# Projecting the scan's first channel group and its step sizes inside the attention before it

### What does this kernel compute?

```python
def mixer(h, ...):
    proj = jnp.einsum('bld,de->ble', h, w_in)
    q, k, v, z, xbc, dt_raw, gates = jnp.split(proj, cuts, axis=-1)
    ...                                        # dilated attention in three groups, new_kv
    xpad = jnp.concatenate([conv_state.astype(xbc.dtype), xbc], axis=1)
    conv = conv_b
    for j in range(CONV_W):
        conv = conv + xpad[:, j:j + l] * conv_w[j]
    xc = jax.nn.silu(conv)
    xs, Bm, Cm = jnp.split(xc, [D_INNER, D_INNER + SSD_GROUPS * D_STATE], axis=-1)
    dt = jax.nn.softplus(dt_raw.astype(jnp.float32) + dt_bias.astype(jnp.float32))
    y, h_last = ssd_scan(xs5, dt, A, Bm, Cm, h0, math.gcd(l, SSD_CHUNK))
    ...                                        # gate, norm, output projections
def trunk(x, ...):
    mo, kv, nc, ns = mixer(rmsnorm(x, norm_mix[i]), ...)
    x = x + mo
    x = x + peer(rmsnorm(x, norm_ffn[i]), ...)   # 16 experts of 16384 for each of 8 heads
    ...
```

### Which lines change?

Group 0's four units are issued in the third attention group, one for each head quarter, after the next quarter's scores. ScalarE copies them to `pad_first`, `x_first`, the place of the scan's `xpad`. The step projection goes to `bank[7]`: token tiles 0 and 1 between the samples' scores and their probabilities, tiles 2, 3 and the samples' part between the two turns of merged rows. The scan's block starts with semaphores set as if both were done, projects units 0 and 1 of group 1, then the small step matmuls, then units 2 and 3; ScalarE's copies follow that order.

```diff
@@ -374,6 +374,8 @@
         self.attT_flat = [mem[:, 8584 + 1056 * i:9640 + 1056 * i] for i in range(2)]
         self.slot = [mem[:, 10696 + 4096 * i:10696 + 4096 * (i + 1)] for i in range(2)]
         self.sum8 = mem[:, 8520:8528]
+        self.x_first = mem[:, 8528:8560].rearrange("p (c b) -> p c b", c=4)
+        self.pad_first = mem[:, 26120:27156].rearrange("p (c t) -> p c t", c=4)
         self.phase = 18888
         self.end = 53200
         self.q_s = mem[0:8, 48592:50128].rearrange("p (g n) -> p g n", g=3)
@@ -518,7 +520,7 @@
             eng.dma_start(merge_in[n].rearrange("p g h c -> p g (h c)"),
                           sh.head_out[:, row:row + P, :].rearrange("g p c -> p g c")).then_inc(a["merge_in"], 16)
 
-    def scalar(act, beside, between=None):
+    def scalar(act, beside, between=None, last_group=None):
 
         def tables():
             table = ins["rope_table"].rearrange("p (n c) -> p n c", c=128)
@@ -617,6 +619,8 @@
             for v in range(4):
                 if g < 2:
                     keep_v(g + 1, attention_items(p, v))
+                elif last_group is not None:
+                    last_group(v)
                 if 4 * g + v >= 2:
                     act.wait_ge(a["out_ready"], 4 * g + v - 1)
                 for w in range(wide(g, v // 2)):
@@ -758,7 +762,7 @@
             merge(n)
         beside(13)
 
-    def tensor(pe, beside, between=None, fill=None):
+    def tensor(pe, beside, between=None, fill=None, last_group=None, between_turns=None):
 
         def token_columns(k, g, t):
 
@@ -857,6 +863,8 @@
         for n in range(2):
             pe.wait_ge(a["merge_rows"], n + 1)
             turn(("att", n), lambda cc: rope_a[:, P * cc:P * cc + P])
+            if n == 0 and between_turns is not None:
+                between_turns()
         beside(13)
         pe.wait_ge(a["turn_free"], len(turns))
         pe.wait_ge(a["out_kept"], 12)
@@ -1009,11 +1017,12 @@
         return probabilities
 
     def tensor(pe):
+        steps_of = lambda tiles: step_products(sh, pe, a, tiles)
 
         def outputs():
             for i in range(3):
 
-                pe.wait_ge(a[f"proj_free{i}"], 9)
+                pe.wait_ge(a[f"proj_free{i}"], 9 if i == 2 else 11)
             pe.wait_ge(a["key_cols"], 24)
             pe.wait_ge(a["new_ready"], 3)
             for g in range(3):
@@ -1023,6 +1032,7 @@
                 last = nc.tensor.matmul(bank[0][0:64, 320 + g:321 + g], new_spread[:, g], m.c(C_ONES, 1, 8),
                                         start=True, stop=True)
             last.then_inc(a["sample_score"], 1)
+            steps_of((0, 1))
             pe.wait_ge(a["probs"], 1)
             for g in range(3):
                 k = SAMPLE_KEYS[g]
@@ -1070,6 +1080,21 @@
     return loads, scalar, vector, tensor
 
 
+def step_products(sh, pe, a, tiles):
+
+    nc, m, bank = sh.nc, sh.m, sh.bank
+    w_dt = m.at(W_DT_AT, 256)
+    pe.wait_ge(sh.s["w_dt_in"], 16)
+    pe.wait_ge(a["out_kept"], 12)
+    for n in tiles:
+        rows, cols = (slice(0, 32), slice(0, N_S)) if n == 4 else (slice(0, P), slice(N_S + P * n, N_S + P * n + P))
+        for k in range(8):
+            lhs, rhs = m.hT[:, k, cols], w_dt[:, 32 * k:32 * k + 32]
+            if n == 4:
+                lhs, rhs = rhs, lhs
+            nc.tensor.matmul(bank[7][rows, 32 * n:32 * n + (N_S if n == 4 else 32)], lhs, rhs, start=(k == 0), stop=(k == 7))
+
+
 def first_attention(sh):
 
     nc, ins, m, bank, s = sh.nc, sh.ins, sh.m, sh.bank, sh.s
@@ -1132,7 +1157,15 @@
                 act.wait_ge(a["inverse"], i + 1)
                 nc.scalar.activation(stat[:, 16 + 3 * i:19 + 2 * i], stat[:, 8 + 3 * i:11 + 2 * i],
                                      ACT.Sqrt).then_inc(a["roots"], 1)
-            scalar_part(act, lambda mark: None, sample_scalar(act))
+
+            def pad(t):
+                act.wait_ge(a["proj_ready"], 28 + t)
+                nc.scalar.copy(m.pad_first[:, t, 3:3 + HALF], bank[t % 2][:, N_S:WX])
+                nc.scalar.copy(m.x_first[:, t], bank[t % 2][:, 0:N_S]).then_inc(a[f"proj_free{t % 2}"], 1)
+
+            scalar_part(act, lambda mark: None, sample_scalar(act), pad)
+            act.wait_ge(a["proj_free0"], 11)
+            act.wait_ge(a["proj_free1"], 11)
 
         @block.vector
         def _(dve):
@@ -1195,7 +1228,19 @@
             turn_rows(0)
             pe.wait_ge(a["columns"], 2 * 3)
             pe.wait_ge(a["sum_ready"], 1)
-            tensor_part(pe, sample_tensor(pe), lambda: turn_rows(1))
+
+            def scan_unit(t):
+                w = m.slot[1]
+                if t == 0:
+                    pe.wait_ge(s["ring_in1"], 16 * 5)
+                pe.wait_ge(a[f"proj_free{t % 2}"], 9 + t // 2)
+                for k in range(8):
+                    last = nc.tensor.matmul(bank[t % 2][:, 0:WX], w[:, 512 * k + P * t:512 * k + P * t + P],
+                                            m.hT[:, k, 0:WX], start=(k == 0), stop=(k == 7))
+                last.then_inc(a["proj_ready"], 1)
+
+            tensor_part(pe, sample_tensor(pe), lambda: turn_rows(1), last_group=scan_unit,
+                        between_turns=lambda: step_products(sh, pe, a, (2, 3, 4)))
 
 
 def mixer_and_peer(sh):
@@ -1539,6 +1584,10 @@
         @block.scalar
         def _(act):
 
+            act.sem_inc(a["proj_free0"], 2)
+            act.sem_inc(a["proj_free1"], 2)
+            act.sem_inc(a["pad_ready"], 1)
+            nc.scalar.copy(conv_tail[:, 0:4], xpad[0][:, :, HALF:HALF + 3]).then_inc(a["tails"], 1)
             act.wait_ge(a["dt_steps"], 1)
             nc.scalar.activation(soft_b, soft_b, ACT.Exp, scale=-1.0).then_inc(a["dt_b"], 1)
             nc.scalar.activation(exp_a[:, 0:32], m.head_rows[:, 32:64], ACT.Exp)
@@ -1680,15 +1729,15 @@
 
             def ssd(p):
                 if p == 0:
-                    for t in range(4):
-                        pad(p, 0, t)
+                    pad(p, 1, 0)
+                    pad(p, 1, 1)
                     act.wait_ge(a["dt_steps"], 4)
                     nc.scalar.activation(from_start, from_start, ACT.Exp)
                     nc.scalar.activation(to_end, to_end, ACT.Exp)
                     nc.scalar.activation(chunk_decay, chunk_decay, ACT.Exp).then_inc(a["dt_b"], 1)
                     tap(p, 0)
                     silu(p, 0)
-                    for t in range(4):
+                    for t in range(2, 4):
                         pad(p, 1, t)
                 else:
                     act.wait_ge(a["x_spilled"], 16 * 4)
@@ -1993,9 +2042,9 @@
             link(nc.vector.memset(soft_a, 0.0))
             dve.wait_ge(a["conv_in"], 16)
             dve.wait_ge(a["dt_products"], 1)
-            nc.vector.tensor_tensor(by_head(soft_a[:, 0:128]), by_head(bank[5][:, 0:128]),
+            nc.vector.tensor_tensor(by_head(soft_a[:, 0:128]), by_head(bank[7][:, 0:128]),
                                     m.head_rows[:, 0:32].unsqueeze(1).to_broadcast([P, 4, 32]), ALU.add)
-            link(nc.vector.tensor_scalar(soft_a[0:32, 128:136], bank[6][0:32, 0:8], m.head_cols[:, 0:1], None, ALU.add))
+            link(nc.vector.tensor_scalar(soft_a[0:32, 128:136], bank[7][0:32, 128:136], m.head_cols[:, 0:1], None, ALU.add))
             link(nc.vector.tensor_scalar(soft_b, soft_a, -1.0, None, ALU.mult))
             nc.vector.tensor_tensor(soft_b, soft_b, soft_a, ALU.max).then_inc(a["dt_steps"], 1)
             dve.wait_ge(a["dt_b"], 2)
@@ -2019,7 +2068,7 @@
                 if g:
                     dve.wait_ge(a["conv_rows"], g)
                 nc.vector.tensor_copy(window[:, :, :, 0:3], conv_state[:, 4 * g:4 * g + 4])
-                nc.vector.tensor_copy(window[:, :, :, 3], x_new[g % 2]).then_inc(a["window_ready"], 1)
+                nc.vector.tensor_copy(window[:, :, :, 3], x_new[g % 2] if g else m.x_first).then_inc(a["window_ready"], 1)
                 dve.wait_ge(a["window_ready"], g + 1)
 
             def conv(p, g):
@@ -2567,15 +2616,8 @@
 
         @block.tensor
         def _(pe):
-            pe.wait_ge(s["w_dt_in"], 16)
-            for n in range(4):
-                for k in range(8):
-                    nc.tensor.matmul(bank[5][:, 32 * n:32 * n + 32], m.hT[:, k, N_S + P * n:N_S + P * n + P],
-                                     w_dt[:, 32 * k:32 * k + 32], start=(k == 0), stop=(k == 7))
-            for k in range(8):
-                last = nc.tensor.matmul(bank[6][0:32, 0:8], w_dt[:, 32 * k:32 * k + 32], m.hT[:, k, 0:N_S],
-                                        start=(k == 0), stop=(k == 7))
-            last.then_inc(a["dt_products"], 1)
+            pe.sem_inc(a["dt_products"], 1)
+            pe.sem_inc(a["proj_ready"], 4)
 
             def next_unit(key, u):
 
@@ -2679,8 +2721,8 @@
 
             def ssd(p):
                 if p == 0:
-                    for t in range(4):
-                        project(p, "x", 0, t)
+                    for t in range(2):
+                        project(p, "x", 1, t)
```

### What does the profiler show before the change?

One profiled execution on the slowest core, in us unless ns is written; L12 is line 12 of the kernel. 1 busy time (PEld: TensorE's weight loads), 2 busy tenths in 40 slices (PEclk: granted clock), 3 DMA queues, 4 the chain that ended last, 5 costly groups with the idle time before them and its releaser, 6 DMA issues.

```text
span 2663.1 us, 24259 instructions
## 1 busy us (share of the span) xinstructions
PE 1904.8 (72%) x8506; PEld 1144.7 (43%) x8506; DVE 1472.6 (55%) x3330; ACT 485.5 (18%) x1292; POOL 1183.7 (44%) x1179
## 2 busy tenths in 40 slices
PE   7998899979989997778886777996113135433776
PEld 3444677758756555656543545564001001100212
DVE  3434267771128777787878554032699976653001
ACT  1223155542011122233221200011000100001011
POOL 1102011110006445342767756456366677777672
PEclk9988699989999997788897888998556556766788
DMA  5545345544439877764999999999999999999994
GB/s 222 207 161 172 109 181 190 190 158 157 174 116 384 290 271 276 286 232 171 370 376 352 387 350 405 365 414 400 333 367 382 355 403 409 409 409 407 401 396 182
DMA packets 189865, 786.90 MB, mean 295 GB/s; under 512 B 22160, under 2 KB 26576, under 8 KB 178480
## 3 DMA queue, kind: packets, MB, share of 16 engines
q0 software_dynamic: 161152, 588.44, 58.4%
q1 hardware_dynamic: 17424, 174.24, 17.0%
q10 hardware_dynamic: 11168, 22.66, 2.3%
HBM read 757.67 MB, written 27.59 MB: 295 GB/s over the span
## 4 chain that ended last, share of the span: by engine, by line
PE 36%; DVE 19%; DMA 14%; POOL 11%; issue 6%; ACT 3%; ACTq 0%; POOLq 0%; DVEq 0%
PE bank L2596 15%; POOL mem L1482 11%; DVE mem L2396 8%; DMA mem<-in_peer_v,mem 7%; DMA mem<-in_peer_u,mem 6%; PE bank L792 4%; PE bank L2863 4%; PE bank L2616 3%; PE bank L2777 2%; PE pair L2909 2%; DVE mem L2044 1%; PE bank L843 1%; PE pair L2673 1%; DMA head_out<-mem 1%; DVE mem L2318 1%
## 5 line engine op out<-in xcount | busy, mean ns | idle before, releaser
L1482 POOL DMA_INDIRECT mem<-in_peer_u,mem x520 | 574.4, 1105 | 650.4 <-DVE mem L2396 304.9
L2863 PE MATMUL bank<-mem 128*32 128x512 f32 x2048 | 342.7, 804 | 539.2 <-DMA mem<-in_peer_v,mem 539.2
L1482 POOL DMA_INDIRECT mem<-in_peer_v,mem x520 | 523.8, 1007 | 263.7 <-issue 143.5
L2596 PE MATMUL bank<-mem 128*128 128x264 f32 (+1 forms) x2688 | 621.7, 392 | 18.2 <-DVE mem L2062 11.5
L2596 PEld LDWEIGHTS bank<-mem 128*128 128x128 f32 x2688 | 520.1, 195 | 128.4 <-issue 25.7
L2863 PEld LDWEIGHTS bank<-mem 128*32 128x32 f32 x2048 | 72.1, 131 | 762.3 <-issue 760.0
L2396 DVE CUSTOM_DVE_ANT_0 mem<-mem,pair 128x1024 f32<-128x1024 f32 x256 | 301.8, 1218 | 167.9 <-DMA mem<-in_peer_u,mem 166.8
L2396 DVE CUSTOM_DVE_ANT_1 mem<-mem 128x1024 f32<-128x1024 f32 x256 | 302.1, 1223 | 108.2 <-DMA mem<-in_peer_u,mem 106.1
L792 PE MATMUL bank<-mem 128*128 128x512 f32 x576 | 267.5, 622 | 3.6 <-DVE mem L675 2.7
L792 PEld LDWEIGHTS bank<-mem 128*128 128x128 f32 x576 | 114.8, 203 | 146.3 <-issue 145.0
L2616 PE MATMUL bank<-mem 128*128 128x512 f32 x256 | 113.6, 596 | 0.0
(11 more groups left out here) (339 smaller groups left out, 2203.2 us busy)
## 6 DMA issues: line engine op xcount, KB each, us to landing
mem<-in_stream SPq DMA_DIRECT2D x74, 2048.0 KB, 9.3
mem<-in_peer_u,mem POOLq DMA_INDIRECT x520, 8.2
mem<-in_peer_v,mem POOLq DMA_INDIRECT x520, 10.1
mem<-in_cache POOLq DMA_DIRECT2D x32, 256.0 KB, 5.0
mem<-in_state_ssm POOLq DMA_DIRECT2D x16, 512.0 KB, 5.5
mem<-bc_spill POOLq DMA_DIRECT2D x8, 1024.0 KB, 5.1
out_ssm_sample<-mem POOLq DMA_DIRECT2D x16, 512.0 KB, 5.0
out_kv<-mem ACTq DMA_DIRECT2D x9, 512.0 KB, 10.1
```

Source lines behind the costliest of these rows:

```text
L1482: nc.gpsimd.indirect_dma_start(buf, None, ins[table], bass.IndirectOffsetOnAxis(idx, 0)).then_inc(arrived, 16)
L2596: last = nc.tensor.matmul(out[:, cols], w[:, width * k + P * t:width * k + P * t + P], src[:, k, cols], start=(k == 0), stop=(k == n_k - 1))
L2863: last = nc.tensor.matmul(acc[half][32 * j:32 * j + 32, :], wide[(group // 4) % 2][:, at:at + 32], row_buf[ROWS["v", i][0]][:, 512 * half: ...
```

### How fast was the old version?

| | before |
|---|---|
| median of 3 runs | 2662.8 us (2661.15 to 2665.53) |
| profiled execution | 2664.91 us, span 2663.1 us, mean granted TensorE clock 0.824 |
| busy, share of span | TensorE 72%, VectorE 55%, GpSimd 44%, ScalarE 18% |
| chain that ended last | TensorE 36%, VectorE 19%, DMA 14%, GpSimd 11% |
| border of the two blocks | 297.6 us |

### Faster or slower?

Run time went down by 0.67%.

The changed kernel took 2645.35 us (median of 4 runs, 2642.93 to 2648.24) against 2663.92 us for the kernel before; the ratio is 0.9933, 95% interval 0.9920 to 0.9947, so by it 17.9 us less, 14.1 to 21.3.

What follows compares the result with a forecast made beforehand. TensorE was taken to bound the kernel on both sides of the border between first attention and scan; 23 us off the block's start less 9 us of cost in the attention gave 14 us faster, 2649 us, range 2638 to 2658.

Steps and rivals of the forecast that it cites:

- What the block lost: Start of the scan's block: 25 us remain if the clock rises early, 30 if 20 us run at half speed; 23 less.
- What the units cost in the third attention group: Third attention group: one wait of 2.13 us hides one unit, denser work holds the clock up; 14.8 us cost about 7.
- What the steps cost: Behind the third group: the step projection meets waits of 2.57 and 5.34 us and costs 0 to 7 us, say 2.
- The slower case: Third group stays at half clock: units 27 us beyond the wait, steps 7, 25 gained, near 2672 us; chance of slower 0.06.
- What the new order gained: Scan's block: two units run beside the convolution, no longer waiting behind ScalarE's tanh; counted within the 23 us less.

### Why was the prediction right, and where a term was off?

The prediction was 2649 us, 14 us faster, with a range of 2638 to 2658. The kernel measured 2645.35 us, 17.9 us faster by its ratio. The main cause is the one it named: TensorE's matmuls left the start of the scan's block, where nothing else runs, and went into the attention, where part of their time was idle or half-speed anyway. The block's start, from its first matmul to the scan's first transpose, fell from 51.2 to 23.0 us; the attention grew by 11.3 us; that is 16.9 us, and the measured time has 17.9 (14.1 to 21.3). Each move gains by itself: with the four projections of the scan's first group moved alone (the units) the kernel was 9.3 us faster, with the step projection moved alone (the steps) 6.9. The misses of the terms partly cancel: the block gave 5.2 us more than forecast and the third group cost 0.5 less, while the steps cost 2.3 more and the border 0.45, so the total came nearer than its largest term.

**What the block lost: 23 us forecast, 28.2 measured.** This is the term that was mis-sized. The forecast let 25 to 30 us remain, 30 if the first 20 us ran at half speed; 23.0 remained. The units come first now and pay for the start at half clock, but no more than before: the first two took 10.08 us, 2.7 over their 7.40 at full clock, and before the change the four units behind the step projection had taken 17.35, 2.6 over 14.8. So the step projection's 14.8 us, all at half clock, left whole. Before, the granted clock was 0.50 from the block's start at 297.6 us to 318 and 1.00 from 320; after, it was 0.50 from the start at 304.3 us to 309 and 1.00 from 310. With the moved work left out altogether the first two units took 10.35 us, so the work newly put ahead of the border is not what kept this price low. Each move by itself gave the same account: with the units alone moved the block took 36.42 us, with the steps alone 36.38, each 14.8 us less than before.

**What the units cost in the third attention group: 7 us forecast, 6.5 measured.** The step held, and so did its reason. One unit was put into each quarter of this group, where the forecast counted on a wait of 2.13 us and on a higher clock for the group's own matmuls. The four units took 16.7 us there (5.26, 3.83, 3.83, 3.78). The wait hides some of it, and the group's own matmuls became shorter: the products with the values fell from 1.97 to 1.10 us, the scores from 2.07 to 1.16. From 250 to 260 us the granted clock was 1.00 instead of 0.50. In a kernel with all four units put into the last quarter the earlier quarters stayed at 1.97 and 2.07 us and the group took 38.98 us instead of 30.71, so within the group it is the spreading that pays. That is one execution; over its runs that kernel was 4.6 us slower than the changed one, with intervals that overlap. The Trainium skill, in "TensorE: Matmul & The Clock Gate", section "Part 1: The HAM clock gate", says that the throttled clock is the default state and that activity releases it; the third group agrees, at 1.00 from 250 to 260 us with the units and 0.50 without.

**What the steps cost: 2 us forecast, 4.3 measured.** The two waits of TensorE behind the third group, 2.57 and 5.34 us, were filled as forecast, but the step projection ran mostly at half clock (0.97 of full speed from 267 to 269 us, 0.50 from there to 273 and again in its second part): 5.40 and 7.83 us, so 2.8 and 2.5 stuck out; the samples' part grew by 2.1 us and the way between the two turns of merged rows behind it by 2.2. Another 0.45 us came at the border, which the forecast left out.

**What was feared and did not come.** The slower case needed the clock at half throughout the third group. With the units spread over it the mean granted clock of the group was 0.94, in two kernels. It stayed low, at 0.56 to 0.58, where there were none: before the change, with the steps alone moved, with the moved work left out, and in the first three quarters of the kernel that had all four units in the last.

**What the new order gained.** The forecast counted two units beside the convolution instead of behind ScalarE's tanh. They are off the chain now. The order is not the source of the gain: before the change these units had waited only 0.40 us for ScalarE, and with the units alone moved, in the new order, the block shortened by no more than their own work. But the old order was not run with both moves, and by an estimate it would no longer be free. If all else kept its time, the step matmuls could start when VectorE has their inputs, at 311.5 us instead of 314.4, and the tanh would end near 323 instead of 325.9; two units of 7.39 us behind it would end near 330, some 3 us later than the 327.4 at which the transposes start now.

**What followed.** The gain reached the end: from the scan's first transpose to the end of the program the profiles before and after take 2314.3 and 2313.7 us. What stays open is a few microseconds in every comparison of single executions: over all profiled kernels, stretches of the same code differ by up to 4.6 us ahead of the third group and by up to 6.1 behind the scan's first transpose.

### What carries over to other kernels?

When one engine alone fills the start of a stage, look for its idle and its half-clock time in the stage before, and move work there in small pieces between the short operations, not as a block: in the profiled executions the four units (16.7 us of matmuls) lengthened their stretch by 6.5 us spread over four quarters, and by 14.8 us in one lump. Sum such a move by what both stretches take at their granted clock before and after, not by the work alone. A wait hides work only by the time that the work takes at the clock granted there: 5.40 and 7.83 us went into waits of 2.57 and 5.34.

### What did the runs show of the hardware that was not expected?

TensorE can be without any idle time and stay at half clock. With the step projection alone moved into the attention, it was busy for 10.00 us of 10 from 280 to 290 us and again from 290 to 300, and the granted clock was 0.50 in both. With the first group's units alone moved, where a wait of 3.09 us stood ahead of the samples' probabilities, the same matmuls of the samples ran at 0.83 from 280 to 290 us (busy us and instructions of TensorE, its weight loads, VectorE, ScalarE and GpSimd; then granted clock, DMA share, GB/s):

```profile
280.00:290.00 10.00, 10.00 (x76) 2.05 (x72) 5.22 (x15) 0.22 (x1) 0.00 (x0) 0.83 0.01 2
```

That is 76 instructions in the slice against 48. The step projection itself is another case: at the start of the scan's block, before the change, TensorE was busy for the whole of its 14.8 us at 0.50. By the same section of the Trainium skill's "TensorE: Matmul & The Clock Gate" the busy state is the one at full speed; if busy is read as a profile counts it, these rows do not agree with that, and the measurement decides: here a busy engine was not enough.

So filling a wait can cost more than the work that sticks out of it. With the step projection alone moved, 7.04 us of it went to a wait of 2.57 us, and the samples' part grew by 10.6 us: some 4.5 us stuck out of the wait, and the samples' matmuls behind it went from 15.0 us to 21.4. These matmuls took 15.0 to 15.1 us, at 0.73, in the three kernels with a wait ahead of them. With step projection ahead of them they took 15.1, 18.3 and 21.4 us, at 0.72, 0.59 and 0.50; the third group ahead of that had had 0.94 where they took 15.1 and 0.56 where they took 21.4. These are single executions, and what decides between them was not tried.
